# Masked values on ScalarE, group statistics behind the value product, and an earlier copy of the query latents

## The diff under test

Three things move in the first stage. The masked values `VM` (s = 1, 2, 3) are made by ScalarE with a scaled copy, right after the root of the key latents, and no longer by VectorE behind its reciprocal. On VectorE, the group statistics of the chunk before move from the end of s = 1 to s = 2, behind the value product; the group normalisation moves from ahead of that product to behind the key latents of s = 2; its root on ScalarE moves behind the masked values. On ScalarE, the copy of the turned query latents is put ahead of the root of the next chunk's row statistics (`deviation`).

```diff
--- before.py
+++ after.py
@@ -212,7 +212,7 @@
     g_const, a_const, v_const, a_w, v_w, v_pos = sem("g_const"), sem("a_const"), sem("v_const"), sem("a_w"), sem("v_w"), sem("v_pos")
     g_trig, a_trig, a_sx, v_st, a_sd, v_xr = sem("g_trig"), sem("a_trig"), sem("a_sx"), sem("v_st"), sem("a_sd"), sem("v_xr")
     p_rk, p_rv, p_ck, p_rq, p_rg, p_cq = sem("p_rk"), sem("p_rv"), sem("p_ck"), sem("p_rq"), sem("p_rg"), sem("p_cq")
-    v_rk, v_ve, v_vm, v_ck, v_rq, v_cqn, v_pt = (sem("v_rk"), sem("v_ve"), sem("v_vm"), sem("v_ck"), sem("v_rq"),
+    v_rk, v_ve, a_vm, v_ck, v_rq, v_cqn, v_pt = (sem("v_rk"), sem("v_ve"), sem("a_vm"), sem("v_ck"), sem("v_rq"),
                                                  sem("v_cqn"), sem("v_pt"))
     a_rc, a_rcq, a_sg, a_tc, a_tk, a_qk, a_gn, a_cq, a_ro = (sem("a_rc"), sem("a_rcq"), sem("a_sg"), sem("a_tc"), sem("a_tk"),
                                                              sem("a_qk"), sem("a_gn"), sem("a_cq"), sem("a_ro"))
@@ -314,7 +314,7 @@
                 hs_ = slice(h * 128, (h + 1) * 128)
                 ins = e.matmul(banks[4][:, hs_], lhsT=KB[s][:, hs_], rhs=ve_of(n)[:, hs_], start=(s == 0 and h == 0), stop=(s == 3 and h == 3))
             if s >= 1:
-                e.wait_ge(v_vm, 3 * c + s)
+                e.wait_ge(a_vm, 3 * c + s)
                 for h in range(4):
                     hs_ = slice(h * 128, (h + 1) * 128)
                     ins = e.matmul(banks[5][:, hs_], lhsT=KB[s][:, hs_], rhs=VM[s % 2][:, hs_], start=(s == 1 and h == 0), stop=(s == 3 and h == 3))
@@ -443,15 +443,21 @@
         deviation(0)
         for n in range(NB):
             c, s = n // 4, n % 4
-            if s == 2 and c >= 1:
-                e.wait_ge(v_gn, c)
-                e.activation(out=gnst[:, 36:40], in_=gnst[:, 32:36], func=AF.Sqrt).then_inc(a_gn, 1)
             e.wait_ge(p_ck, n + 1)
             ca.settle()
             bank = banks[(2, 8, 11, 15)[s] % 4]
             ca.mark(e.activation(out=junk[:, 0:256], in_=bank[:, 0:256], func=AF.Square, accum_out=css[:, n:n + 1]))
             ca.settle()
             e.activation(out=csd[:, n:n + 1], in_=css[:, n:n + 1], func=AF.Sqrt, bias=xep[:, n:n + 1], scale=1.0 / 256).then_inc(a_rc, 1)
+            if s >= 1:
+
+                e.wait_ge(v_ve, n + 1)
+                if s == 3:
+                    e.wait_ge(p_u, n - 1)
+                e.activation(out=VM[s % 2], in_=VE[s], func=AF.Copy, scale=bef[:, (c % 2) * 4 + s:(c % 2) * 4 + s + 1]).then_inc(a_vm, 1)
+            if s == 2 and c >= 1:
+                e.wait_ge(v_gn, c)
+                e.activation(out=gnst[:, 36:40], in_=gnst[:, 32:36], func=AF.Sqrt).then_inc(a_gn, 1)
             if s == 0:
                 e.wait_ge(p_cq, c + 1)
                 ca.mark(e.activation(out=junk[:, 0:384], in_=banks[1][:, 0:384], func=AF.Square, accum_out=qst[:, 3 * c:3 * c + 1]))
@@ -474,10 +480,10 @@
                 e.wait_ge(p_tq, c + 1)
                 e.copy(out=qkT, in_=banks[6].bitcast(BF16)).then_inc(a_qk, 1)
             if s == 2:
+                e.wait_ge(p_tcq, c + 1)
+                e.copy(out=cq3[:, :, c * 128:(c + 1) * 128], in_=banks[6].bitcast(BF16)[:, 0:384].rearrange("p (k t) -> p k t", k=3)).then_inc(a_cq, 1)
                 if c + 1 < NCH:
                     deviation(c + 1)
-                e.wait_ge(p_tcq, c + 1)
-                e.copy(out=cq3[:, :, c * 128:(c + 1) * 128], in_=banks[6].bitcast(BF16)[:, 0:384].rearrange("p (k t) -> p k t", k=3)).then_inc(a_cq, 1)
             if s == 3 and c >= 1:
                 e.wait_ge(p_tro, c)
                 e.copy(out=rt3[:, :, (c - 1) * 128:c * 128], in_=banks[6].bitcast(BF16)[:, 0:512].rearrange("p (k t) -> p k t", k=4)).then_inc(a_ro, 1)
@@ -579,8 +585,6 @@
             if n >= 2:
                 e.wait_ge(g_kb, n - 1)
             rope_products(rk, t, s, KT1[n % 2], KT2[n % 2]).then_inc(v_rk, 1)
-            if s == 2 and c >= 1:
-                group_norm(c - 1)
             e.wait_ge(p_rv, n + 1)
             e.wait_ge(v_st, c + 1)
             if n >= 4:
@@ -589,13 +593,10 @@
                 e.wait_ge(p_y, c - 1)
             e.tensor_tensor(out=ve_of(n).rearrange("p (h d) -> p h d", h=4), in0=rv.rearrange("p (h d) -> p h d", h=4),
                             in1=dkr[c % 2][:, s * 4:s * 4 + 4].unsqueeze(2).to_broadcast([128, 4, 128]), op=ALU.mult).then_inc(v_ve, 1)
+            if s == 2 and c >= 1:
+                group_stats(c - 1)
             e.wait_ge(a_rc, n + 1)
             cv.mark(e.reciprocal(out=crc[:, n:n + 1], in_=csd[:, n:n + 1]))
-            if s >= 1:
-                e.wait_ge(v_ve, n + 1)
-                if s == 3:
-                    e.wait_ge(p_u, n - 1)
-                e.tensor_scalar(out=VM[s % 2], in0=VE[s], scalar1=bef[:, (c % 2) * 4 + s:(c % 2) * 4 + s + 1], scalar2=None, op0=ALU.mult).then_inc(v_vm, 1)
             if s == 0 and c >= 2:
                 e.wait_ge(p_tc, c - 1)
                 e.wait_ge(g_kr, c - 1)
@@ -617,9 +618,9 @@
                 e.tensor_scalar(out=cqn, in0=banks[1][:, 0:384], scalar1=qst[:, 3 * c + 2:3 * c + 3], scalar2=None, op0=ALU.mult).then_inc(v_cqn, 1)
                 if c >= 1:
                     carry_on(c - 1)
-            if s == 1 and c >= 1:
-                group_stats(c - 1)
             if s == 2:
+                if c >= 1:
+                    group_norm(c - 1)
                 if c + 1 < NCH:
                     row_stats(c + 1)
                 e.wait_ge(p_s, c + 1)
```

## The computation

```python
# token mixer; weights, norms, MLP and embedding gate left out
rq, rk, rv, rg, cq, ckv, kr = split(xn @ w_in)
rq = rope(rq, positions)
rk = rope(rk, positions) * (RET_HEAD_DIM ** -0.5)
ry = retention_chunkwise(rq, rk, rv)
ret_out = silu(rg) * head_groupnorm(ry, ret_gn_w)
q = rmsnorm(cq, mla_q_norm) @ w_uq          # then rope on 32 of 96 dims
kv = rmsnorm(ckv, mla_kv_norm) @ w_ukv      # keys and values of the attention
mla_out = mla_causal(q, k, v)
return concat([ret_out, mla_out]) @ w_o

def retention_chunkwise(q, k, v):
    scores = einsum('bnchd,bnmhd->bnhcm', qc, kc) * D
    inner = einsum('bnhcm,bnmhe->bnche', scores, vc)
    U = einsum('bnmhd,bnmhe,hm->nbhde', kc, vc, zeta)
    def step(R, u):
        return g_chunk * R + u, R
    _, R_prev = scan(step, 0, U)
    cross = einsum('bnchd,nbhde->bnche', qc, R_prev) * xi
    return inner + cross

def head_groupnorm(x, w):
    mu = mean(x); var = mean((x - mu)**2)
    return (x - mu) * rsqrt(var + EPS) * w
```

## Where the time went without the edit

| | us |
|---|---|
| median of 3 runs (lowest, highest) | 1906.82 (1905.29, 2036.31) |
| the profiled execution's own time | 1914.7 |
| its span, slowest core (3), of 1895.4 to 1913.1 | 1913.1 |
| TensorE matmul busy in the span | 1711.7 (89%) |
| VectorE busy | 881.5 (46%) |
| ScalarE busy | 986.3 (52%) |
| TensorE busy in 100 us of the first stage (200 to 300) | 93.24 |
| VectorE, ScalarE, GpSimd busy in those 100 us | 72.08, 55.36, 67.69 |
| granted TensorE clock in those 100 us | 1.00 |

### Its profile

One profiled execution on the slowest core, in us unless ns is written; L12 is line 12 of the kernel. 1 busy time (PEld: TensorE's weight loads), 2 busy tenths in 40 slices (PEclk: granted clock), 3 DMA queues, 4 the chain that ended last, 5 costly groups with the idle time before them and its releaser, 6 DMA issues. The chain is left out here.

```text
span 1913.1 us, 34840 instructions; the slowest of 8 cores (1895.4 to 1913.1 us)
## 1 busy us (share of the span) xinstructions
PE 1711.7 (89%) x11872; PEld 1063.5 (56%) x11872; DVE 881.5 (46%) x1716; ACT 986.3 (52%) x1474; POOL 465.0 (24%) x521
## 2 busy tenths in 40 slices
PE   0599999999949999999999999876999999999998
PEld 0255555555527888888888878432444444444433
DVE  0277677677657474275256332385122222121233
ACT  1445545545416888978978889533112122221243
POOL 2366656656440000000000310234001010010134
PEclk9999999999969999999999999876899999999999
DMA  8544444444160000000000736567713031130662
GB/s 210 179 112 111 112 110 112 111 110 111 24 84 2 2 2 2 2 2 2 1 2 2 121 50 104 147 209 169 145 28 133 1 109 51 28 132 1 176 220 111
DMA packets 55161, 159.56 MB, mean 83 GB/s; under 512 B 15408, under 2 KB 17456, under 8 KB 51760
## 3 DMA queue, kind: packets, MB, share of 16 engines
q1 hardware_dynamic: 35440, 116.11, 18.8%
q0 software_dynamic: 19552, 41.23, 13.7%
HBM read 162.37 MB, written 33.55 MB: 102 GB/s over the span
## 5 line engine op out<-in xcount | busy, mean ns | idle before, releaser
L984 ACT ACTIVATE arena<-ps 128x1024 bf16<-128x1024 f32 x576 | 534.5, 975 | 99.5 <-PE ps L945 72.4
L256 PE MATMUL ps<-arena 128*128 128x512 bf16 (+2 forms) x1920 | 378.2, 353 | 86.0 <-DVE arena L570 65.2
L945 PE MATMUL ps<-arena 128*128 128x256 bf16 (+1 forms) x2304 | 354.0, 266 | 13.3 <-ACT arena L984 10.9
L959 PE MATMUL ps<-arena 128*96 128x256 bf16 (+1 forms) x2304 | 335.9, 267 | 0.4 <-DVE arena L1035 0.4
L256 PEld LDWEIGHTS ps<-arena 128*128 128x128 bf16 x1920 | 183.6, 98 | 265.1 <-issue 103.4
L945 PEld LDWEIGHTS ps<-arena 128*128 128x128 bf16 x2304 | 207.8, 97 | 84.8 <-issue 44.2
L959 PEld LDWEIGHTS ps<-arena 128*96 128x96 bf16 x2304 | 248.5, 123 | 7.7 <-issue 1.4
L1031 DVE RECIPROCAL arena<-ps 32x256 f32<-32x256 f32 x64 | 112.2, 1753 | 172.3 <-PE ps L959 171.7
L1393 ACT ACTIVATE arena<-ps 128x512 f32<-128x512 f32 x88 | 52.6, 598 | 247.4 <-PE ps L1322 247.4
L1320 PE MATMUL ps<-arena 128*128 128x512 bf16 x704 | 173.1, 388 | 1.9 <-DVE arena L1463 1.7
L1443 DVE TENSOR_TENSOR arena<-arena,ps 128x512 bf16<-128x512 f32 x88 | 60.6, 689 | 243.4 <-ACT arena L1393 243.4
(11 more groups left out here) (202 smaller groups left out, 2125.2 us busy)
## 6 DMA issues: line engine op xcount, KB each, us to landing
arena<-x_all SPq DMA_DIRECT2D x80, 512.0 KB, 3.9
arena<-x_turned POOLq DMA_DIRECT2D x16, 1024.0 KB, 8.8
hs<-arena SPq DMA_DIRECT2D x28, 512.0 KB, 3.2
arena<-hs SPq DMA_DIRECT2D x28, 512.0 KB, 5.5
arena<-w_in SPq DMA_DIRECT2D x8, 1360.0 KB, 14.2
out<-arena SPq DMA_DIRECT2D x16, 512.0 KB, 2.6
end<-arena SPq DMA_DIRECT2D x12, 512.0 KB, 4.0
arena<-end SPq DMA_DIRECT2D x12, 512.0 KB, 13.8
```

Source lines behind the costliest of these rows:

```text
L256: ins = e.matmul(bank[:, 0:ncols], lhsT=xt[:, kc, t], rhs=w_in3[:, kc, c0:c0 + ncols], start=(kc == 0), stop=(kc == 7))
L945: ins = e.matmul(ps[:, c0:c0 + n], lhsT=KTS[h % 3][:, blk * 128:(blk + 1) * 128], rhs=QT3[:, h % 2, q], start=True, stop=(kc < 2 * g))
L959: ins = e.matmul(acc[0:96, 256 - n:256], lhsT=VS[h % 3][:, 4 * kc + j, :], rhs=PTS[t % 3][:, j * n:(j + 1) * n], start=(kc == 0 and j == 0 ...
L984: e.activation(out=PTS[t % 3][:, 0:n], in_=pairs[t % 2][:, 0:n], func=AF.Exp).then_inc(a_exp, 1)
```

## Expected

A loop through TensorE, ScalarE and VectorE's gapless list was taken to close the period; 0.46 us of slack less 0.1 plus some 0.2 is 0.55 us, times 15 periods 8 us: 1906.8 to 1898.5 us, range 1889 to 1906.

## On the chip

New time over old: 0.9974, so close to no change.

| | before | after |
|---|---|---|
| median time, us (10 runs each) | 1906.75 | 1902.15 |
| ratio | | 0.9974 (95% interval 0.9962 to 0.9986) |
| span of the profiled cores, us | 1895.4 to 1913.1 | 1887.2 to 1898.6 |
| one period of the first stage, us | 28.70 | 28.34 |
| first to last score product (L628, after L629), us | 429.5 | 424.4 on three cores, 426.0 to 426.3 on five |

The kernel is 4.6 us faster by the medians of the table and 5.1 us by these. The score product is VectorE's masked product of the retention scores at s = 2 (L628, after L629); a period is the distance between the starts of two of them.

What follows compares the result with a forecast made beforehand.

Steps and rivals of the forecast that it cites:

- The three waits on the keys, the latents' copy and the value product come back as a wait on the score product: First stage, TensorE: waits of 16.7, 9.6 and 4.1 us, together 30.4, shorten; all but 8 us returns at L628.
- 0.46 us of slack, less a signal's 0.1, is won in each period: Between the score product's end (416.04) and TensorE's next chunk (416.50): 0.46 us less a signal's 0.1 is won.
- The masked values leave VectorE's unbroken stretch and give another 0.2 us: VectorE, 405.88 to 415.35: two masked values leave the gapless list, 0.1 to 0.2 us each, counted as some 0.2.
- Moving statistics and normalisation leaves the length of the stretch: VectorE's gapless list before the score product: statistics and normalisation move inside it, so its length stays the same.
- the loop that was said to set the period: Queries' latent product on TensorE, ScalarE up to the root, VectorE's gapless list, score product, then TensorE's next chunk.
- The copy on ScalarE adds 0.7 us a period: Slower case: ScalarE's scaled copy delays roots and turned queries, 10 us in all, 1917 us; over 2% slower: chance 0.03.

## Afterwards

### Why the prediction was right in direction and range, and which terms were off

**The main cause of the 4.6 us.** The copy of the turned query latents no longer stands behind the root of the row statistics on ScalarE. Before, the chunk's first projection had to wait, after the row statistics, for that root (0.21 us), the copy (0.46 us) and the turned output (0.38 us). Now it waits for the score product alone. With this exchange alone in the kernel before, the period fell from 28.70 to 28.38 us, against 28.34 for the whole change, and the distance from the first to the last score product from 429.5 to 425.0 us. The time was 1903.83 us beside a median of 1906.74 for the kernel before (ratio of the means 0.9975, 0.9955 to 0.9994; the whole change's is 0.9974), which agrees but is too wide to divide the gain by. The other two moves together brought 0.04 us a period, and with them five cores lost 1.7 us to a fall of the clock, which none did with the exchange alone: the exchange by itself was about as good as the whole change.

**"The three waits on the keys, the latents' copy and the value product come back as a wait on the score product."** Right in the main. All three vanished and the time fell by 4.6 us. Their sum was read too high: of the 30.4 us, one wait of 4.1 us stands ahead of the first full period and stays (4.7 us after), and from 100 to 520 us they are 25.9 us, of which 22.2 came back. The waits on the keys and the value product were slack: with them left in place the gain was complete. In a period they came back in three parts, 0.33 us on the sum of the keys, 0.49 us on the gated product and 0.75 us on the score product; I had only named the last.

**"0.46 us of slack, less a signal's 0.1, is won in each period."** Right: 0.36 us expected, and the distance from the score product's start to the projection's start fell from 1.15 to 0.84 us, 0.31 us. The signal, put at 0.1 us, takes 0.15 (the product ends at 411.61, the projection starts at 411.76).

**"The masked values leave VectorE's unbroken stretch and give another 0.2 us."** This is the step that failed. I took a list without gaps for a list of work. Two of its operations were waits in disguise: a product over four columns took 1.03 us because GpSimd's gated product ran until then. The stretch went from 9.47 to 9.43 us. With the masked values alone moved to ScalarE the period was 28.66 us (0.04 us won) and the time did not move (ratio 1.0002, 0.9991 to 1.0014). With half of GpSimd's work on the rotary angles put behind its gated product in the kernel after, VectorE's list untouched, the period fell from 28.34 to 27.69 us and the time to 1891.97 us (ratio to the kernel before 0.9914, where the whole change has 0.9974). So it was GpSimd's list that closed the loop. The Trainium skill, "SBUF — State Buffer", section "SBUF: two separate sides", says that a VectorE operation in a two-port mode, or one with two SBUF inputs against a GpSimd operation that reads SBUF, shares a port pair with GpSimd, and that whichever starts first holds the pair for the whole instruction while the other blocks. The rows agree: products by a scalar from SBUF to SBUF were held (0.17 us with GpSimd idle, 1.01 us with it at work, ends within 0.03 us of each other), the reciprocal of four columns was not (0.18 us beside GpSimd's gated product), nor was the normalisation, which reads PSUM and took 1.37 us either way. Which mode VectorE was in, no trace here shows.

**"Moving statistics and normalisation leaves the length of the stretch."** Wrong by itself, right in company. Moved alone in the kernel before, they lengthened the period to 28.86 us, since the masked product of s = 2 came to lie on GpSimd's angle work (0.90 us instead of 0.38). In the kernel after, that product is on ScalarE. With the moved statistics in place, taking the masked values off VectorE is worth 28.54 minus 28.34, or 0.20 us; without them, 0.04 us. That the two moves belong together was not in the forecast: that they did no harm in company was luck.

**What the forecast lacked: TensorE's clock.** Five of the eight cores of the kernel after lost 1.6 to 1.7 us in one period, in which the clock was at half for part of the projections; here core 6 (stretch, its length, busy time and instructions of TensorE, its weight loads, VectorE, ScalarE and GpSimd, TensorE's granted clock, DMA share, GB/s):

```profile
435.00:440.00 5.00, 3.53 (x28) 1.98 (x25) 4.68 (x13) 1.34 (x5) 4.04 (x4) 1.00 0.31 105
440.00:445.00 5.00, 4.54 (x14) 1.78 (x15) 4.18 (x12) 2.86 (x7) 2.88 (x8) 0.66 0.01 3
```

**The sum.** Forecast: 0.55 us times 15 periods, 8.3 us. Measured: 0.36 us in a full period; from the first to the last score product 5.1 us on the three cores without that fall and some 3.4 us on the five with it, 4.6 us in the time. The range (1889 to 1906) held, because the largest term, the slack behind the score product, was right; the loop that was said to set the period was not the one that did. The size was forecast nearly twice too large, mostly by the masked values' term (0.2 us for 0.04).

**"The copy on ScalarE adds 0.7 us a period."** The way to a slower time did not come. The masked value takes 0.71 us there, behind the root that VectorE needs; the stretch from the square of the query latents to GpSimd's state product kept its 5.85 us, and no table load stands ahead of it. The real way to a slower time was another: with the copy put back behind the root and the other moves kept, the kernel was slower than before, 1919.76 us (ratio 1.0050), because TensorE's waits ran together into one of 1.7 us and the clock fell to half behind it.

### What to carry to other kernels

An engine's gapless list isn't proof that its work sets the time: look for small operations that take far longer than their like, and for whose end theirs falls on; here a four-column product of 1.03 us, beside a reciprocal of 0.18, pointed at GpSimd. Before counting a wait as gain, follow what the engine waits for next; waits of 16 us on the keys and the value product were worth nothing, and two statements exchanged on ScalarE brought nearly all of the gain. And waits that vanish on one side may run together on another: about as much idle time in one piece cost more than in three.

### What the runs showed of the hardware

- TensorE's granted clock fell from 1.00 to 0.50 (2.4 to 1.2 GHz) behind a pause of 1.7 to 2.0 us that followed one of 0.3 us, for some 3.4 us each, at a cost of 1.7 us: in 5 to 9 periods of each core with the copy put back, in 9 to 12 with the statistics and the normalisation alone moved. Where nearly as much idle time (0.92, 0.27 and 0.72 us) lay apart between projections, as in the kernel before, it fell in no period of the stage. The moves that ran the waits together thus cost 8 to 15 and 15 to 20 us per core. The Trainium skill, "TensorE: Matmul & The Clock Gate", section "Part 1: The HAM clock gate", says that the clock follows how busy the engine has lately been; these rows agree. In the kernel after, whose pauses are mostly 0.33, 0.49 and 0.75 us, the one period with a fall (on five cores) began with a longer pause, 0.59 to 0.69 us; but three cores with 0.61 to 0.68 us there had no fall. With the masked values put back on VectorE the pauses were mostly 0.31, 0.84 and 0.62 us, and two to four periods of each core had a fall. So a single long pause is not needed, and what decides was not settled.
- VectorE's products by a scalar from SBUF to SBUF, even over four columns, were held until the GpSimd operation under way had ended: 0.14 to 0.22 us grew to 0.68 to 1.25 us, a masked product of 512 columns from 0.38 to 0.89 us. The reciprocals on one or four columns kept their 0.15 to 0.18 us beside GpSimd's work, and products that read PSUM kept theirs.
